# Norm sums with stationary operands of 128 columns, and spreads of inverse norms that contract over 128 rows

## The edit

Each sliding window becomes 128 columns wide, so the sums are written as 128 rows of which those past the groups are zero; root and reciprocal are taken of all 128 rows; and the spreads contract over 128 rows, with selecting operands that are zero in the added ones.

```diff
@@ -277,7 +277,7 @@
-        group_mean = m1(1, 2 * GROUPS - 1)[:, 0, :]
+        group_mean = m1(1, GROUPS - 1 + P)[:, 0, :]
@@ -334,11 +334,11 @@
-        pair_mean = m3(1, 4 * HEADS - 2)[:, 0, :]
-        head_mean = m3(1, 2 * KD - 1)[:, 0, :]
+        pair_mean = m3(1, 2 * HEADS - 2 + P)[:, 0, :]
+        head_mean = m3(1, KD - 1 + P)[:, 0, :]
-        q_mean = m3(1, 2 * HEADS - 1)[:, 0, :]
+        q_mean = m3(1, HEADS - 1 + P)[:, 0, :]
@@ -765,13 +765,13 @@
-                last = nc.tensor.matmul(ps[0:GROUPS, 6, 0:SEQ], group_mean[:, GROUPS - 1 - g:2 * GROUPS - 1 - g], sq[:, j, META:T],
+                last = nc.tensor.matmul(ps[:, 6, 0:SEQ], group_mean[:, GROUPS - 1 - g:GROUPS - 1 - g + P], sq[:, j, META:T],
-                nc.tensor.matmul(ps[:, 7 - g // 2, (g % 2) * SEQ:(g % 2 + 1) * SEQ], ident[0:GROUPS, g:g + 1].broadcast_to([GROUPS, P]),
-                                 gate_std[0:GROUPS, 0, :], start=True, stop=True).then_inc(gstat, 1)
+                nc.tensor.matmul(ps[:, 7 - g // 2, (g % 2) * SEQ:(g % 2 + 1) * SEQ], ident[:, g:g + 1].broadcast_to([P, P]),
+                                 gate_std[:, 0, :], start=True, stop=True).then_inc(gstat, 1)
@@ -916,7 +916,7 @@
-                nc.tensor.matmul(ps[0:2 * HEADS, 5, 0:T], pair_mean[:, 2 * (HEADS - 1 - i):2 * (HEADS - 1 - i) + 2 * HEADS],
+                nc.tensor.matmul(ps[:, 5, 0:T], pair_mean[:, 2 * (HEADS - 1 - i):2 * (HEADS - 1 - i) + P],
@@ -941,8 +941,8 @@
-                rows = pair_rows[0:2 * HEADS, row:row + 2, :].rearrange("p a n -> p (a n)")
-                nc.tensor.matmul(ps[:, 5 + i % 3, 0:T], rows, qk_inv[0:2 * HEADS, 0, :],
+                rows = pair_rows[:, row:row + 2, :].rearrange("p a n -> p (a n)")
+                nc.tensor.matmul(ps[:, 5 + i % 3, 0:T], rows, qk_inv[:, 0, :],
@@ -1013,7 +1013,7 @@
-                last = nc.tensor.matmul(ps[0:KD, 2, 0:T], head_mean[:, KD - 1 - i:2 * KD - 1 - i], sq[:, i, :],
+                last = nc.tensor.matmul(ps[:, 2, 0:T], head_mean[:, KD - 1 - i:KD - 1 - i + P], sq[:, i, :],
@@ -1070,7 +1070,7 @@
-                nc.tensor.matmul(ps[:, 4 + i % 4, 0:T], ident[0:KD, i:i + 1].broadcast_to([KD, P]), o_inv[0:KD, 0, :],
+                nc.tensor.matmul(ps[:, 4 + i % 4, 0:T], ident[:, i:i + 1].broadcast_to([P, P]), o_inv[:, 0, :],
@@ -1153,7 +1153,7 @@
-                nc.tensor.matmul(ps[0:HEADS, 4, 0:SEQ], q_mean[:, HEADS - 1 - hd:2 * HEADS - 1 - hd], sq[:, 2 * hd % 8, 0:SEQ],
+                nc.tensor.matmul(ps[:, 4, 0:SEQ], q_mean[:, HEADS - 1 - hd:HEADS - 1 - hd + P], sq[:, 2 * hd % 8, 0:SEQ],
@@ -1504,7 +1504,7 @@
-            V_.reciprocal(gate_std[0:GROUPS, 0, :], gate_std[0:GROUPS, 0, :]).then_inc(gstd_done, 1)
+            V_.reciprocal(gate_std[:, 0, :], gate_std[:, 0, :]).then_inc(gstd_done, 1)
@@ -1853,7 +1853,7 @@
-            V_.reciprocal(qk_inv[0:2 * HEADS, 0, :], qk_inv[0:2 * HEADS, 0, :]).then_inc(head_inverse, 1)
+            V_.reciprocal(qk_inv[:, 0, :], qk_inv[:, 0, :]).then_inc(head_inverse, 1)
@@ -1880,7 +1880,7 @@
-            V_.reciprocal(o_inv[0:KD, 0, :], o_inv[0:KD, 0, :]).then_inc(head_inverse, 1)
+            V_.reciprocal(o_inv[:, 0, :], o_inv[:, 0, :]).then_inc(head_inverse, 1)
@@ -2170,7 +2170,7 @@
-            A_(gate_std[0:GROUPS, 0, :], ps[0:GROUPS, 6, 0:SEQ], ACT.Sqrt, bias=eps[EPS_1][0:GROUPS]).then_inc(gstd_done, 1)
+            A_(gate_std[:, 0, :], ps[:, 6, 0:SEQ], ACT.Sqrt, bias=eps[EPS_1]).then_inc(gstd_done, 1)
@@ -2307,7 +2307,7 @@
-            A_(qk_inv[0:2 * HEADS, 0, :], ps[0:2 * HEADS, 5, 0:T], ACT.Sqrt, bias=eps[EPS_2][0:2 * HEADS]).then_inc(head_root, 1)
+            A_(qk_inv[:, 0, :], ps[:, 5, 0:T], ACT.Sqrt, bias=eps[EPS_2]).then_inc(head_root, 1)
@@ -2372,7 +2372,7 @@
-            A_(o_inv[0:KD, 0, :], ps[0:KD, 2, 0:T], ACT.Sqrt, bias=eps[EPS_2][0:KD]).then_inc(head_root, 1)
+            A_(o_inv[:, 0, :], ps[:, 2, 0:T], ACT.Sqrt, bias=eps[EPS_2]).then_inc(head_root, 1)
@@ -2594,7 +2594,7 @@
-            nc.gpsimd.tensor_copy(pair_rows[0:2 * HEADS, :, :], bc(ident[0:2 * HEADS, 0:2 * HEADS], 2, 64))
+            nc.gpsimd.tensor_copy(pair_rows[:, :, :], bc(ident[:, 0:2 * HEADS], 2, 64))
```

## The computation

```python
yg = y.reshape(b, l, SSD_GROUPS, D_SSD // SSD_GROUPS)
yg = yg * lax.rsqrt(jnp.mean(yg * yg, axis=-1, keepdims=True) + EPS)
...
def _rms_norm(x, g=None, eps=1e-6):
    xf = x.astype(jnp.float32)
    y = xf * lax.rsqrt(jnp.mean(xf * xf, axis=-1, keepdims=True) + eps)
...
q = _rms_norm(q.reshape(bsz, t, A_HEADS, 2, A_HD), qk_norm[0])
k = _rms_norm(k.reshape(bsz, t, A_HEADS, 2, A_HD), qk_norm[1])
...
o = _rms_norm(o, subln) * (1.0 - lambda_init)
...
q_abs = _rms_norm(q_abs.reshape(bsz, t, B_HEADS, B_KV_RANK), q_norm)
```

## Where the time went without the edit

| | before |
|---|---|
| time, median of 3 | 2277.86 us (2277.47 to 2278.12) |
| span of the profiled execution | 2276.2 us |
| TensorE busy | 2198.8 us (97%) |
| TensorE weight loads busy | 2033.2 us (89%) |
| VectorE busy | 1609.5 us (71%) |
| ScalarE busy | 1195.7 us (53%) |
| GpSimd busy | 319.0 us (14%) |
| chain that ended last, TensorE's share | 85% |
| granted clock, 204 to 208 us | 0.60 |
| mean of one weight load: L919 (32 columns), L1156 (16), L1016 (8), L768 (4) | 108, 96, 114, 84 ns |
| mean of one weight load of 128 columns, L945 | 188 ns |
| instructions of L919, L1156, L1016, L768 | 32, 32, 16, 16 |
| instructions of the spreads L945, L1073, L773 | 32, 16, 8 |

### Profiler output for the unedited kernel

One profiled execution on the slowest core, in us unless ns is written; L12 is line 12 of the kernel. 1 busy time (PEld: TensorE's weight loads), 2 busy tenths in 40 slices (PEclk: granted clock), 3 DMA queues, 4 the chain that ended last, 5 costly groups with the idle time before them and its releaser, 6 DMA issues.

```text
span 2276.2 us, 42952 instructions
## 1 busy us (share of the span) xinstructions
PE 2198.8 (97%) x15644; PEld 2033.2 (89%) x15644; DVE 1609.5 (71%) x2891; ACT 1195.7 (53%) x1739; POOL 319.0 (14%) x220
## 2 busy tenths in 40 slices
PE   7988999999998999999999999999999999999999
PEld 6986899999997788888899998789999999768998
DVE  6797579999859755555687654667667766866764
ACT  5455357777777655555544443634444434764443
POOL 4785100000007300000011000010000001231000
PEclk9999999999999999999999999889999999999999
DMA  4432556666662366666655554135565556304665
GB/s 160 149 103 84 157 185 185 185 185 185 185 179 100 100 188 187 190 186 189 207 176 173 184 167 117 51 102 173 173 183 180 173 173 191 105 26 139 184 181 179
DMA packets 107976, 359.57 MB, mean 158 GB/s; under 512 B 12992, under 2 KB 21568, under 8 KB 107760
## 3 DMA queue, kind: packets, MB, share of 16 engines
q1 hardware_dynamic: 105792, 354.04, 51.8%
q10 hardware_dynamic: 2096, 4.36, 0.6%
HBM read 356.22 MB, written 6.46 MB: 159 GB/s over the span
## 4 chain that ended last, share of the span: by engine, by line
PE 85%; DVE 8%; ACT 2%; POOL 2%; issue 1%; DMA 1%; SPq 0%; ACTq 0%; DVEq 0%; POOLq 0%
PE ps L548 20%; PE ps L550 19%; PE ps L549 19%; PE ps L854 16%; PE ps L786 3%; DVE hot_keys L1643 2%; DVE big L1652 2%; DVE ring_lo L438 1%; PE ps L1184 1%; POOL ring_lo L438 1%; POOL slot_t L2544 1%; ACT w_hi L432 1%; POOL big L2563 0%; PE ps L919 0%; PE ps L1233 0%
## 5 line engine op out<-in xcount | busy, mean ns | idle before, releaser
L432 ACT ACTIVATE w_hi<-ring 128x1024 fp32r<-128x1024 f32 x640 | 676.1, 1057 | 471.0 <-DMA ring<-in_ffn_in_dram 146.4
L438 DVE TENSOR_TENSOR ring_lo<-ring,w_hi 128x1024 fp32r<-128x1024 f32 x600 | 749.8, 1251 | 232.7 <-ACT w_hi L432 228.6
L548 PE MATMUL ps<-hw_hi,w_hi 128*128 128x272 f32 (+1 forms) x3104 | 893.4, 288 | 11.4 <-DVE ring_lo L438 3.0
L550 PE MATMUL ps<-hw_hi,ring_lo 128*128 128x272 f32 (+1 forms) x3104 | 888.7, 286 | 0.0
L549 PE MATMUL ps<-hw_lo,w_hi 128*128 128x272 f32 (+1 forms) x3104 | 887.1, 286 | 0.0
L548 PEld LDWEIGHTS ps<-hw_hi,w_hi 128*128 128x128 f32 x3104 | 589.0, 190 | 24.8 <-issue 8.8
L550 PEld LDWEIGHTS ps<-hw_hi,ring_lo 128*128 128x128 f32 x3104 | 589.3, 190 | 0.0
L549 PEld LDWEIGHTS ps<-hw_lo,w_hi 128*128 128x128 f32 x3104 | 587.7, 189 | 0.1
L854 PE MATMUL ps<-w_hi,hid_parts 128*128 128x512 f32 x1024 | 279.7, 395 | 2.3 <-DVE hid_parts L1671 2.3
L854 PEld LDWEIGHTS ps<-w_hi,hid_parts 128*128 128x128 f32 x1024 | 192.8, 188 | 47.4 <-issue 2.5
L548 PE MATMUL ps<-gated_hi,w_hi 128*128 128x272 f32 (+1 forms) x704 | 201.7, 287 | 3.6 <-DVE big L1738 3.6
(11 more groups left out here) (441 smaller groups left out, 2573.8 us busy)
## 6 DMA issues: line engine op xcount, KB each, us to landing
ring<-in_ffn_in_dram SPq DMA_DIRECT2D x176, 512.0 KB, 3.6
ring<-in_down_dram SPq DMA_DIRECT2D x128, 512.0 KB, 4.2
ring<-in_up_dram SPq DMA_DIRECT2D x128, 512.0 KB, 3.6
ring<-in_ffn_out_dram SPq DMA_DIRECT2D x96, 512.0 KB, 3.7
ring<-in_a_in_dram SPq DMA_DIRECT2D x24, 512.0 KB, 3.6
ring<-in_xbc_dram SPq DMA_DIRECT2D x16, 512.0 KB, 3.6
ring<-in_conf_dram SPq DMA_DIRECT2D x16, 512.0 KB, 3.6
ring<-in_mix_out_dram SPq DMA_DIRECT2D x16, 512.0 KB, 3.6
```

Of the source, the lines that this page charges most:

```text
L432: nc.scalar.activation(w_hi[:, u % RING, :], ring[:, u % RING, :], ACT.Copy).then_inc(hi_done, 1)
L438: eng.tensor_tensor(ring_lo[:, u % RING, :], ring[:, u % RING, :], w_hi[:, u % RING, :].bitcast(F32), ALU.subtract).then_inc(split_done, 1)
L548: nc.tensor.matmul(bank_out, w_hi[:, b, w], hi(k0 + k), start=start and k == 0, stop=False)
L550: last = nc.tensor.matmul(bank_out, ring_lo[:, b, w], hi(k0 + k), start=False, stop=stop and k == m - 1)
```

## Timing with the edit

New time over old: 0.9925, so faster.

| | before | changed kernel |
|---|---|---|
| median, first set | 2277.99 us (2277.47 to 2280.19, 4 executions) | 2264.28 us (2259.17 to 4307.33, 4 executions) |
| ratio, first set | | 0.9925, 95% interval 0.9907 to 0.9943 |
| median, second set | 2279.17 us (2270.81 to 2285.99, 15 executions) | 2259.72 us (2256.92 to 2264.29, 6 executions) |
| ratio, second set | | 0.9918, 95% interval 0.9895 to 0.9941 |

The changed kernel is faster. By medians the gain is 13.7 us in the first set and 19.5 us in the second; the ratios say 17.1 us (0.0075 x 2278, interval 13.0 to 21.2) and 18.7 us (0.0082 x 2279, interval 13.4 to 23.9). One execution of the first set took 4307.33 us, for a reason that nothing on record shows; it counts in the median (2263.87 us without it) and is left out of the ratio.

The account below looks back on a forecast made before the run. The prediction took TensorE, through its granted clock, to bound every place touched. Gains of 5.4 (output norm), 3.5 (query and key norm) and 0.8 us (gate norm), less 0.5 for loads, net 9.2: 2268.7 us, range 2263.5 to 2274.5.

Parts of the forecast that it names:

- Rows count and columns hardly do; the widened sums do not pay.: All norms: contraction rows decide TensorE's granted clock, columns hardly; spreads over 128 rows bring the gain, 128-column sums none.
- 96 loads grow, 0.5 us of cost.: Widened sums and spreads: 96 weight loads grow from about 0.10 to 0.19 us, mostly hidden behind products; costs 0.5 us.
- the clock still falls ahead of them, and with 128 rows it returns some 4 us into them: 5.4 us.: Output norm: clock falls at about 1485 us, returns 4 us into the spreads, not near 1502; 5.4 us gained.
- the 1 us set aside for VectorE: Output norm: VectorE and each spread's turn-round take back about 1 of the 6.4 us gained.
- Query and key spreads: 3.5 us.: Query and key norm: at most 5 us to win; attention products stay and VectorE is near behind, so 3.5 us.
- Gate norm: 0.8 us.: Gate norm, 204 to 208 us at 0.60 clock: 3.2 us slow, gain 1.6 us at most, 0.8 likely.
- The clock shifts elsewhere in attention and takes part of it back: Weaker rival, attention: the low clock moves elsewhere and takes back part of the gain; no size or own chance given.
- The ten sums and ten spreads of the forecast: Kernel before: ten spreads over 8 rows take 4.89 us; ten sums, 128 rows by 8 columns, bring the clock back.
- the 7 us from 1420 us on, at 0.74: Kernel before, 1420 to 1427 us: TensorE busy 6.94 of 7.00 us at a granted clock of 0.74.
- it loses 2.4 GHz while it works without a pause: Kernel before, 1420 to 1427 us: TensorE loses full clock while continuously busy, mostly on products contracting over 32 rows.

## Review

### Why the prediction was right in its direction and too small

The main cause of the gain is twofold. First, the spreads over 128 rows kept or brought back the clock of 2.4 GHz: in the traces of the changed kernel 4.45 us among the query and key spreads and 7.9 us at the output spreads, and with the rows of all spreads widened and the sums left narrow the kernel took 2265.01 us against 2279.2 us. Second, and not forecast, the query and key sums with 128 stationary columns no longer held up the weight loads on both sides of them: 4.7 us, and with these sums alone widened the kernel took 2272.29 us against 2279.2 us, with 4.63 us of it seen in that stage. The forecast was 9.2 us net (2268.7 us, 2263.5 to 2274.5). The first median, 2264.28 us, lies inside that range, but the ratios put the gain at 17.1 and 18.7 us and the second median at 2259.72 us, below the range.

**"Rows count and columns hardly do; the widened sums do not pay." This is the step that failed, in its second half.** It was read from the clock alone: sums of 8 columns had brought the clock back, so columns seemed free. The cost of a narrow stationary operand was not in the clock but in the order of loads and products. In a kernel with narrow sums, the distance from the product ahead of a sum to the second product behind it was 1.03 us; with wide sums it was 0.71. In the time lines the narrow load started with its own product instead of under the one before, and so did the wide load after it. The distances in all eight traces agree with this; why the loads have to wait was not tested. The Trainium skill, in TensorEngine Tiling (Array Packing), section Key Properties, says that a change of tiling mode, not just of tile, makes TensorE drain; the traces agree in what is seen around a sum of 128 rows by 32 columns, two switches for 0.32 us, though they show no mode as such. Whether a wide sum pays depends on its place: the 16-column sums of the second attention sit beside products that wait for a split of weights, and hardly anything was gained from 1900 us on. Two traces with 6.8 us at 1.2 GHz there can be compared: with all sums and rows wide it lost 0.65 us, with the rows alone wide 0.83 us.

**"96 loads grow, 0.5 us of cost."** The loads did grow (TensorE's loads are busy 7.2 us more over the kernel) but they lie under products: at full clock eight spread instructions over 8 or over 128 rows took 2.09 and 2.10 us, and the query and key sums, whose 32 loads grew too, made their stage 4.7 us shorter. This term of the sum had the wrong sign.

**Output spreads: "the clock still falls ahead of them, and with 128 rows it returns some 4 us into them: 5.4 us."** The mechanism was right. With the output spreads alone widened, they began at 1.2 GHz and the clock was back after 3.3 us, where it had been low for 17.1 us; this was worth 6.84 us. In both traces of the changed kernel the clock did not fall there at all, and 7.9 us came. The term was too small because 1.2 GHz lasted 13.7 us less and not 12.8, and because the 1 us set aside for VectorE did not show in the net gain. One thing was not foreseen. A round of one spread and three products, from spread to spread, went from 2.18 us (1490.90 to 1493.08) to 0.83 us (1476.56 to 1477.39), and doubling the clock explains only 1.09 of it:

```profile
1490.90 1.27 PE L1073 MATMUL ps<-big,con 8*128 8x272 f32 x2
1492.10 0.60 PE L548 MATMUL ps<-o_hi,w_hi 128*128 128x272 f32 x1
...
1490.90 0.50 PEld L1073 LDWEIGHTS ps<-big,con 8*128 8x128 f32 x2 [0.25 <-DVE o_lo L1887]
1492.10 0.29 PEld L548 LDWEIGHTS ps<-o_hi,w_hi 128*128 128x128 f32 x1 [0.70 <-issue]
```

```profile
1476.56 0.62 PE L1073 MATMUL ps<-big,con 128*128 128x272 f32 x2
1477.39 0.62 PE L1073 MATMUL ps<-big,con 128*128 128x272 f32 x2
```

In the kernel before (first rows; PEld marks the weight loads) the spread over 8 rows and the product behind it start together with their loads, as around a narrow sum. So a spread over few rows between products over 128 rows also costs open loads, an estimated 0.26 us of each such round at full clock (1.09 less 0.83). Over the three rounds that is 0.8 us, which may have made good what VectorE took back. That the wide output sums keep the clock over the idle time was tried and fell: with them the clock was low again for 3.6 us from the first spread.

**Query and key spreads: 3.5 us.** The traces of the changed kernel gained 4.45 us against the one trace of before. That trace had 10.2 us at 1.2 GHz there, the most of any: the four other kernels with narrow spreads gained 2.89, 1.42, 2.66 and 1.12 us in the stretch without any change in its spreads. Against the mean of the five (1.6 us) the rows are worth about 2.8 us. All three traces with wide rows had a granted clock of 1.00 over the whole stretch, so as far as three traces can show it, what the rows give is that the loss no longer depends on the execution.

**Gate norm: 0.8 us.** Against the one trace of before almost nothing came: from 190 to 220 us the two traces of the changed kernel gained 0.26 and 0.29 us, with 3.4 us at 1.2 GHz near the spreads as before. But that trace did well there. Of the other four with gate spreads over 4 rows three lost 1.47 to 1.63 us in this stretch and one 0.08, and the one with the rows alone widened gained 1.84. The means of five and three traces differ by 1.7 us, so the gain that was forecast may be there; so few traces do not settle it.

**"The clock shifts elsewhere in attention and takes part of it back", the weaker rival.** The first trace of the changed kernel lost 6.21 us in the second attention and behind it, with 3.4 us near 1933 us and 10.3 us near 2040 us at about 1.2 GHz where the trace before had none. The second trace of the same kernel had 6.8 us near 1940 us and none at the end, and lost 0.65 us. The three kernels that change nothing near it lost 4.9, 6.3 and 7.3 us there. So it is chance of the execution, in which the profiled execution of the kernel before had been lucky, and not a cost of the change. The clock also goes with the spread of single executions: of the kernel before, the shortest (2270.81 us) had a mean granted clock of 0.992 and the longest (2285.99 us) 0.984. That difference, 0.008 of 2279 us, is an estimated 18 us, and the two lie 15.2 us apart.

The 3.1 us between 1432 and 1480 us were not forecast either. Ahead of and in the first output sums the clock was low for 3.4 us instead of 10.2, which is worth half the difference, 3.4 us. Neither the wide output sums with wide output spreads (0.14 us) nor the wide query and key sums (0.01 us) bring that alone; rows alone brought 1.33 and sums alone 1.77 us. It goes with an earlier arrival at these heads, and its cause stays open.

Two readings of the kernel before want a correction. The ten sums and ten spreads of the forecast are ten instructions, five of each; the times are right. And the 7 us from 1420 us on, at 0.74, were not evenly slow:

```profile
1420.00:1423.30 3.30, 3.30 (x15) 2.60 (x15) 2.96 (x7) 0.00 (x0) 0.00 (x0) 1.00 0.53 154
1423.30:1427.00 3.70, 3.64 (x38) 2.13 (x38) 2.11 (x10) 0.00 (x0) 0.00 (x0) 0.51 0.02 7
```

In the first 3.3 us TensorE ran spreads over 32 rows without a pause at full clock, and then the clock fell. Most of the slow time behind it was spent on attention products over 64 rows. So "it loses 2.4 GHz while it works without a pause" stands, and what ran just before the fall were spreads over 32 rows.

The share of busy time alone does not tell the clock. From 1420 to 1427 us TensorE had been busy 6.94 of 7.00 us and still lost half its clock at 1423.3 us. With wide sums and narrow spreads the clock fell 2.6 us into spreads over 8 rows and stayed low through 10.40 us of unbroken work. The Trainium skill, in TensorE: Matmul & The Clock Gate, section What's actually happening, explains the clock by how busy TensorE has been; by that rule these stretches would have been at 2.4 GHz and widening the rows would have given nothing. Here the measurement decides. The closest comparison is the head of the output spreads, in the kernel before and then with the output spreads alone widened:

```profile
1485.06:1488.36 3.30, 3.26 (x7) 2.48 (x8) 1.49 (x4) 0.86 (x2) 0.00 (x0) 0.50 0.00 0
...
1485.00:1488.30 3.30, 3.26 (x7) 2.52 (x8) 1.48 (x4) 0.86 (x2) 0.00 (x0) 0.50 0.00 0
```

TensorE is busy 3.26 of 3.30 us in both. Its first eight spread instructions, back to back, start at the same distances from the first of them, the eighth 3.33 us behind it. Then, with 128 rows, the clock was back at once; with 8 rows it stayed at 1.2 GHz until 1502 us. The open loads around spreads between wide products are not the reason for this, as no wide product stands among these eight instructions.

### What to carry to other kernels

A TensorE stage that is busy all the time can still run at half clock: look at the granted clock of the stretch, and where products contract over few rows, pad them with zero rows. That cost TensorE no time here (2.09 and 2.10 us for eight spread instructions), nor the wait for root and reciprocal (2.44 and 2.47 us). Only 4, 8 and 32 rows were tried against 128. A narrow stationary operand among wide ones left its own load and the next one open, 0.32 us each time here; pad its columns too, at least where TensorE sets the pace. And before a stretch at low clock is put down to a change, look whether a second trace of the same kernel has it.

### What the runs showed of the hardware

- With output spreads whose added 120 rows were all zero the clock was back after 3.3 us; with 8 rows it stayed at 1.2 GHz for 17.1 us.
- Eight stationary columns with 128 rows did not prevent the clock from rising (in the kernel before 0.54 during ten such instructions, 1.00 right after), and 128 columns with 8 rows did not hold it (0.51 over 10.40 us).
- From the product ahead of a sum to the second product behind it, start to start, it is 1.03 us with a sum of 32 columns between products of 128, and 0.71 us with a sum of 128 columns.
- Around spreads over 8 rows, as around sums of 32 columns, the loads start together with their own products and not under the product before.
- The same instructions at the end of the second attention ran at a granted clock of 0.51 in one execution and 1.00 in another, worth about 5 us of a 2260 us kernel.
